# Gate and up products of a two-block model: high and low stream as one product of 512 columns

## The chip, the cores and the metric

The kernel runs on one core of one Trainium2 chip. The time is the device time in microseconds of one execution; the kernel before was timed three times. Beside the timed executions there is one profiled execution, and every row quoted here is from its trace.

## The reference, cut to what matters

The program runs two stacks of layers on 256 tokens of width 1024. What the change touches are the five dense feed-forward blocks: four of width 2816 in the first stack, and one of width 3584 in the second. Everything is fp32.

```python
def swiglu(h, w13, w2):
    gate, up = jnp.split(h @ w13, 2, axis=-1)
    return (jax.nn.silu(gate) * up) @ w2
...
        x = x + FFN_HALF * swiglu(rms_norm(x, norm_g[layer, 0]), ffn_w13[layer, 0], ffn_w2[layer, 0])
...
        x = x + FFN_HALF * swiglu(rms_norm(x, norm_g[layer, 2]), ffn_w13[layer, 1], ffn_w2[layer, 1])
...
def swiglu_2(x, w1, w3, w2):
    return (jax.nn.silu(x @ w1) * (x @ w3)) @ w2
...
        if l % 2 == 0:
            f = swiglu_2(h2, ffn_w1[j], ffn_w3[j], ffn_w2[j])
```

The layers between them (short convolution, attention, recurrences) and the mixture of experts at the end are not touched.

## The kernel before

**Weights in units.** All dense weights come from memory as a stream of units of 1 MB (128 partitions x 2048 floats), through a ring of three (`ring`, loaded by SyncE). A unit has two halves. A feed-forward block is cut into chunks of 256 hidden features, 11 chunks for width 2816 and 14 for 3584. A chunk i has three units: gate, up, down. They come in the order gate 0, up 0, gate 1, up 1, down 0, gate 2, up 2, down 1, and so on; the last two are down of the last chunk but one and down of the last.

**High and low parts.** TensorE takes a faster number format (`fp32r`, rounded). To keep fp32 precision each operand is split into a high part, the rounded value, and a low part, the rest. ScalarE makes the high part of a half unit (`half_hi`, line 1434, helper `hi`), GpSimd the low part (`half_lo`, line 622, helper `low`, weights minus high part). Both exist three times (HALVES = 3), so ScalarE may write the high part of half h+3 when TensorE is through with half h. The stream x is held as `h_hi` and `h_lo`, and the hidden activations as `hid_hi` and `hid_lo`. `products` (lines 660 to 662) then makes three matmuls for each pair of tiles: high weights x high stream, high weights x low stream, low weights x high stream, each of 256 columns (the tokens), summed in a PSUM bank.

**Gate and up, TensorE.** `gate_up` calls `split_columns` for the gate and for the up unit: two halves m of 8 k-tiles with 3 products, 48 products a unit. The halves' results stand side by side in one bank of 512 columns. `pair` names four banks, two for even and two for odd chunks, so gate and up of chunk i+1 go to other banks than those of chunk i. `down` needs `hid_ready` of its chunk, and has 48 products too.

**Hidden activations, VectorE** (`hidden`, lines 2057 to 2070): when the gate unit is done, gate times `rs_x` (the stream's norm) from the bank into `sg` (line 2058), which lets ScalarE apply silu in place (`silu`, line 1520); when the up unit is done, up times `rs_x` into `hid` (line 2061); then `sg` x `hid` (2065), the rounded copy `hid_hi` (2067), and `hid_lo` (2069), which releases `down` of the chunk. After the first chunks of a block VectorE also does work for later layers (`beside`, 4 or 5 pieces, one after each of the first chunks): norm products of the memory tokens (line 2232), rotary angles (lines 2192 to 2207) and the like.

**Order on ScalarE.** In a block ScalarE's queue has the high parts of the halves in order, each behind the wait for TensorE's half h-3, and silu of a chunk behind the high part that the up unit's end lets it write. For the last chunk, silu stands between the gate unit's and the up unit's high parts. A silu that has to wait holds up the high parts behind it.

**Names.** ffn00, ffn01, ffn10, ffn11 are the four blocks of 11 chunks, ffn2 is the one of 14. In the trace ffn00 runs up to about 205 us.

## Time and profile before

| what | value |
|---|---|
| time, median of 3 runs | 3162.09 us (3161.82 to 3164.43) |
| time of the profiled execution | 3160.58 us |
| its span, first to last instruction | 3158.8 us |
| mean granted TensorE clock | 0.996 |
| TensorE matmuls busy | 97% of the span |
| VectorE busy | 65% |
| ScalarE busy | 55% |
| GpSimd busy | 42% (until about 2120 us 63%) |
| mean HBM traffic | 223 GB/s |

The profile counts an engine as busy while any of its instructions is open; matmuls overlap one another, so a matmul's recorded duration (281 ns at 256 columns) is no measure of what it costs in a row. What it costs is the distance from one start to the next. GpSimd's 63% is its 1340.8 us over the 2121.1 us until its last instruction starts. VectorE instructions whose duration differs from one execution of the same line to the next are waiting inside the instruction: that time counts as busy.

### The profile page before, as it was taken

What the parts mean: (1) busy time and instruction counts of PE and PEld (TensorE: products, weight loads), DVE (VectorE), ACT (ScalarE), POOL (GpSimd) and SP (SyncE); (2) the same over time, 40 slices, a digit from 0 to 9 for tenths busy, and PEclk for the clock granted to TensorE, in tenths of its full rate; (3) what the DMA queues carried; (4) which work ended last, traced back from release to release, by engine and by line L of the source; (5) the groups of instructions that cost most, each with busy time, mean ns of one, the idle gap of its engine ahead of it and who ended that gap; (6) DMA issues with size and microseconds to landing.
All of it is one profiled execution on the core that took longest, in us unless ns stands there. A gap on an engine that the chain in (4) does not pass through costs nothing.

```text
span 3158.8 us, 53072 instructions
## 1 busy us (share of the span) xinstructions
PE 3077.9 (97%) x20582; PEld 2830.0 (90%) x20582; DVE 2038.7 (65%) x2122; ACT 1726.5 (55%) x2031; POOL 1340.8 (42%) x587
## 2 busy tenths in 40 slices
PE   8999999999899999999999999999999999999998
PEld 8998999998699999899999998997888888888887
DVE  8554745544434374375634651739899899999997
ACT  5443445442244344645444546447777777777775
POOL 6763777771057564397877744770000000000000
PEclk9999999999999999999999999999999999999999
DMA  6543554544154443344555433457998998998985
GB/s 251 184 172 125 187 186 174 186 173 147 67 184 182 171 149 143 120 174 180 189 184 182 180 126 136 158 200 292 349 368 341 367 355 343 375 350 341 376 341 214
DMA packets 97229, 704.28 MB, mean 223 GB/s; under 512 B 10928, under 2 KB 10928, under 8 KB 11600
## 3 DMA queue, kind: packets, MB, share of 16 engines
q1 hardware_dynamic: 96768, 700.26, 59.1%
q8 instruction: 93, 1.52, 0.2%
q10 hardware_dynamic: 288, 2.10, 0.2%
q14 instruction: 32, 0.26, 0.0%
q0 software_dynamic: 48, 0.13, 0.0%
HBM read 701.40 MB, written 1.05 MB: 222 GB/s over the span
## 4 chain that ended last, share of the span: by engine, by line
PE 82%; issue 10%; POOL 4%; DVE 3%; ACT 1%; DVEq 0%; POOLq 0%; ACTq 0%
PE bank L660 24%; PE bank L661 24%; PE bank L662 24%; POOL half_lo L622 4%; PE bank L1161 2%; PE bank L1303 1%; PE bank L807 1%; DVE expert_parts L2669 1%; PE bank L1349 1%; PE bank L1200 0%; PE bank L909 0%; PE bank L1174 0%; PE bank L1321 0%; PE bank L931 0%; PE bank L810 0%
## 5 line engine op out<-in xcount | busy, mean ns | idle before, releaser
L622 POOL TENSOR_TENSOR half_lo<-ring,half_hi 128x1024 fp32r<-128x1024 f32 x582 | 1339.9, 2309 | 781.5 <-ACT half_hi L1434 780.7
L1434 ACT ACTIVATE half_hi<-ring 128x1024 fp32r<-128x1024 f32 x582 | 615.1, 1062 | 760.0 <-PE bank L662 707.1
L660 PE MATMUL bank<-h_hi,half_hi 128*128 128x256 f32 x2928 | 830.9, 284 | 15.9 <-POOL half_lo L622 15.9
L661 PE MATMUL bank<-h_lo,half_hi 128*128 128x256 f32 x2928 | 823.0, 281 | 0.0
L662 PE MATMUL bank<-h_hi,half_lo 128*128 128x256 f32 x2928 | 822.7, 281 | 0.0
L660 PEld LDWEIGHTS bank<-h_hi,half_hi 128*128 128x128 f32 x2928 | 552.6, 189 | 23.2 <-POOL half_lo L622 15.7
L661 PEld LDWEIGHTS bank<-h_lo,half_hi 128*128 128x128 f32 x2928 | 551.6, 188 | 0.7
L662 PEld LDWEIGHTS bank<-h_hi,half_lo 128*128 128x128 f32 x2928 | 551.4, 188 | 0.0
L1896 ACT ACTIVATE expert_parts<-ring 128x1024 fp32r<-128x1024 f32 x336 | 337.4, 1055 | 109.5 <-PE bank L662 109.5
L660 PE MATMUL bank<-expert_parts,h_hi 128*128 128x512 f32 x896 | 354.4, 396 | 8.3 <-DVE expert_parts L2669 5.6
L662 PE MATMUL bank<-expert_parts,h_hi 128*128 128x512 f32 x896 | 349.4, 390 | 0.0
L660 PE MATMUL bank<-hid_hi,half_hi 128*128 128x256 f32 x992 | 280.1, 282 | 0.0
L662 PE MATMUL bank<-hid_hi,half_lo 128*128 128x256 f32 x992 | 278.6, 281 | 0.0
L2669 DVE TENSOR_TENSOR expert_parts<-ring,expert_parts 128x1024 fp32r<-128x1024 f32 x224 | 262.6, 1219 | 23.2 <-ACT expert_parts L1896 22.7
L661 PE MATMUL bank<-expert_parts,h_hi 128*128 128x512 f32 x672 | 261.8, 390 | 0.0
L661 PE MATMUL bank<-hid_lo,half_hi 128*128 128x256 f32 x928 | 260.8, 281 | 0.0
L1896 ACT ACTIVATE expert_parts<-kept 128x1024 fp32r<-128x1024 f32 x224 | 225.1, 1054 | 41.3 <-PE bank L662 39.1
L660 PEld LDWEIGHTS bank<-expert_parts,h_hi 128*128 128x128 f32 x896 | 168.3, 188 | 45.2 <-DVE expert_parts L2669 10.3
L662 PEld LDWEIGHTS bank<-expert_parts,h_hi 128*128 128x128 f32 x896 | 168.2, 188 | 35.7
L660 PEld LDWEIGHTS bank<-hid_hi,half_hi 128*128 128x128 f32 x992 | 187.0, 188 | 0.8 <-issue 0.7
L662 PEld LDWEIGHTS bank<-hid_hi,half_lo 128*128 128x128 f32 x992 | 186.8, 188 | 0.0
L2061 DVE TENSOR_TENSOR hid<-bank,rs 128x512 f32<-128x512 f32 x58 | 40.0, 689 | 214.5 <-PE bank L662 214.5
(408 smaller groups left out, 5565.3 us busy)
## 6 DMA issues: line engine op xcount, KB each, us to landing
ring<-stream SPq DMA_DIRECT2D x327, 1024.0 KB, 4.8
ring<-experts SPq DMA_DIRECT2D x168, 1024.0 KB, 6.7
kept<-experts SPq DMA_DIRECT2D x112, 1024.0 KB, 7.1
lent<-experts SPq DMA_DIRECT2D x56, 1024.0 KB, 6.9
lent<-mem ACTq DMA_DIRECT2D x2, 1024.0 KB, 6.5
con<-consts SPq DMA_DIRECT2D x1, 1505.0 KB, 11.9
kept<-x_in SPq DMA_DIRECT2D x1, 1024.0 KB, 4.8
kept<-mem SPq DMA_DIRECT2D x1, 1024.0 KB, 15.9
```

Source lines behind the costliest of these rows:

```text
L622: nc.gpsimd.tensor_tensor(half_lo[h % HALVES], by_tile(ring[:, u % RING, s * HALF:(s + 1) * HALF]), half_hi[h % HALVES].bitcast(F32), ALU. ...
L660: mm(dst, w_hi, x_hi, start=start, stop=False, skip_group_check=shared)
L661: mm(dst, w_hi, x_lo, start=False, stop=False, skip_group_check=shared)
L662: return mm(dst, w_lo, x_hi, start=False, stop=stop, skip_group_check=shared)
L807: last = mm(b[:, m * 256:m * 256 + 256], src[:, k, m * PARTS:(m + 1) * PARTS], cols, start=k == 0, stop=k == KT - 1)
L1161: last = mm(bank[4 + g][:, m * TOK:(m + 1) * TOK], w[:, (2 * g + k) * 256 + m * PARTS:(2 * g + k) * 256 + (m + 1) * PARTS], src[:, 2 * g + ...
L1303: last = mm(bank[2 + half][:, k * SLOTS:(k + 1) * SLOTS], x2[:, m, (4 * half + k) * PARTS:(4 * half + k + 1) * PARTS], onehot[:, m, :], st ...
L1349: last = nc.tensor.transpose(bank[4][:, s * SLOTS:(s + 1) * SLOTS], hid[:, i % 2, s * PARTS:(s + 1) * PARTS], C("ident"))
L1434: nc.scalar.activation(half_hi[h % HALVES], by_tile(ring[:, u % RING, s * HALF:(s + 1) * HALF]), ACT.Copy).then_inc(hi_ready, 1)
L1896: nc.scalar.activation(w_hi[u % RING][:, s * HALF:(s + 1) * HALF], expert_ring[u % BODY][:, s * HALF:(s + 1) * HALF], ACT.Copy).then_inc(m ...
L2061: v.tensor_tensor(hid[:, odd, :].rearrange("p (m t) -> p m t", m=2), two(bank[pair[odd][1]]), both(rs_x), ALU.mult).then_inc(hid_step, 1)
L2669: v.tensor_tensor(w_lo[u % RING][:, s * HALF:(s + 1) * HALF], expert_ring[u % BODY][:, s * HALF:(s + 1) * HALF], w_hi[u % RING][:, s * HAL ...
```

## The change

The two streams get one tensor, `h_set` [128, 2, 2080], so that one access pattern can read 256 columns of the high and 256 of the low stream. From chunk 2 of each block on, `wide_columns` takes the place of `split_columns`: for each k-tile one product of 512 columns (high weights x high and low stream) and one of 256 (low weights x high stream, added to the high columns). A half of a unit now fills a whole bank: columns 0 to 255 hold the sum of two of the three terms, columns 256 to 511 the third. Gate goes to `pair[0]` and up to `pair[1]` in every chunk, so TensorE waits before gate for `gate_scaled` of the chunk before, and before up for its `hid_step`.

On VectorE `scaled` replaces the two products with `rs_x` for chunks from 2 on: a `tensor_reduce` for each of the two banks adds its two parts and writes `sg` or `hid` in SBUF; then, behind a wait for the semaphore `parts_added`, a product of that tile with `rs_x` in place.

```diff
--- before.py
+++ after.py
@@ -262,7 +262,8 @@
 
         half_rows = [sb("half_hi", [PARTS, 3120], F32R), sb("half_lo", [PARTS, 3120], F32R)]
         half_hi, half_lo = ([row_tiles(a, at, 8, WROW, PARTS) for at in places] for a, places in zip(half_rows, HALF_AT))
-        h_rows = [sb("h_hi", [PARTS, 2080], F32R), sb("h_lo", [PARTS, 2048], F32R)]
+        h_set = sb("h_set", [PARTS, 2, 2080], F32R)
+        h_rows = [h_set[:, i, :] for i in range(2)]
         h_hi, h_lo = (row_tiles(a, at, KT, XROW, TOK) for a, at in zip(h_rows, H_AT))
         hid_rows = [sb("hid_hi", [PARTS, 1024], F32R), sb("hid_lo", [PARTS, 1024], F32R)]
         hid_hi, hid_lo = (row_tiles(a, at, 2, 512, 512) for a, at in zip(hid_rows, HID_AT))
@@ -340,6 +341,7 @@
         h_hi_ready = sem("h_hi_ready")
         h_split = sem("h_split")
         hid_step = sem("hid_step")
+        parts_added = sem("parts_added")
         quad_read = sem("quad_read")
         loaded = sem("loaded")
         gains_loaded = sem("gains_loaded")
@@ -673,6 +675,22 @@
                                         h_lo[:, k, :], k == 0, k == KT - 1)
                     last.then_inc(first_done if m == 0 else unit_done, 1)
 
+            def wide_columns(pair, u, r=0):
+
+                for m in range(2):
+                    w_hi, w_lo = half(u, m, r)
+                    both_parts, high_part = two(bank[pair[m]]), bank[pair[m]][:, 0:TOK]
+                    for k in range(KT):
+                        def high_weights(stop):
+                            return mm(both_parts, w_hi[:, k, :], h_set[:, :, k * XROW:k * XROW + TOK], start=k == 0, stop=stop,
+                                      skip_group_check=True)
+                        if k < KT - 1:
+                            high_weights(False)
+                        last = mm(high_part, w_lo[:, k, :], h_hi[:, k, :], start=False, stop=False, skip_group_check=True)
+                        if k == KT - 1:
+                            last = high_weights(True)
+                    last.then_inc(first_done if m == 0 else unit_done, 1)
+
             def parted(b, u, x_hi, x_lo, token_major, ready=None):
 
                 for s in range(2):
@@ -856,8 +874,11 @@
                 pair = ffn_banks(u0)
 
                 def gate_up(i, u, r=0):
-                    for s in range(2):
-                        split_columns(bank[pair[i % 2][s]], u + s, r)
+
+                    pe.wait_ge(gate_scaled, 2 * r + (h0 + i))
+                    wide_columns(pair[0], u, r)
+                    pe.wait_ge(hid_step, 6 * r + (3 * (h0 + i) - 2))
+                    wide_columns(pair[1], u + 1, r)
 
                 def down(i, u, r=0):
 
@@ -2052,14 +2073,23 @@
             def ffn(u0, nf, scale, beside=(), sums=None):
                 h0 = t.now("hid")
                 pair = ffn_banks(u0)
+                a0 = 2 * t.now("wide")
+
+                def scaled(i, odd, s, dst):
+
+                    dve.wait_ge(unit_done, ffn_unit(u0, i) + (s + 1))
+                    out = dst[:, odd, :].rearrange("p (m t) -> p m t", m=2)
+                    if type(i) is int and i < 2:
+                        return v.tensor_tensor(out, two(bank[pair[odd][s]]), both(rs_x), ALU.mult)
+                    for m in range(2):
+                        last = v.tensor_reduce(out[:, m, :], bank[pair[s][m]][:, :].rearrange("p (s t) -> p t s", s=2), AXX, ALU.add)
+                    last.then_inc(parts_added, 1)
+                    dve.wait_ge(parts_added, 2 * i + (a0 + s - 3))
+                    return v.tensor_tensor(out, out, both(rs_x), ALU.mult)
 
                 def hidden(i, odd):
-                    dve.wait_ge(unit_done, ffn_unit(u0, i) + 1)
-                    v.tensor_tensor(sg[:, odd, :].rearrange("p (m t) -> p m t", m=2), two(bank[pair[odd][0]]), both(rs_x),
-                                    ALU.mult).then_inc(gate_scaled, 1)
-                    dve.wait_ge(unit_done, ffn_unit(u0, i) + 2)
-                    v.tensor_tensor(hid[:, odd, :].rearrange("p (m t) -> p m t", m=2), two(bank[pair[odd][1]]), both(rs_x),
-                                    ALU.mult).then_inc(hid_step, 1)
+                    scaled(i, odd, 0, sg).then_inc(gate_scaled, 1)
+                    scaled(i, odd, 1, hid).then_inc(hid_step, 1)
                     dve.wait_ge(hid_step, 3 * i + (3 * h0 + 1))
                     dve.wait_ge(sg_ready, i + (h0 + 1))
                     v.tensor_tensor(hid[:, odd, :], sg[:, odd, :], hid[:, odd, :], ALU.mult).then_inc(hid_step, 1)
@@ -2076,6 +2106,7 @@
                     sums()
                 by_pairs(dve, nf, max(2, len(beside) + len(beside) % 2), hidden)
                 t.add("hid", nf)
+                t.add("wide", nf - 2)
                 for j in range(4):
                     if j < 3:
                         dve.wait_ge(pair_done, t.add("pair", 1))
```

VectorE, chunk 5 of ffn00 with what the kernel before has there (up to the release of `down`; `sg`, `hid`, `rs` as above):

```order
L2058 TENSOR_TENSOR sg<-bank,rs 128x512 [waits unit_done]
L2061 TENSOR_TENSOR hid<-bank,rs 128x512 [waits unit_done]
L2065 TENSOR_TENSOR hid<-sg,hid 128x512 [waits sg_ready,hid_step]
L2067 CAST hid_hi<-hid 128x512 [waits hid_step]
L2069 TENSOR_TENSOR hid_lo<-hid,hid_hi 128x512 [waits hid_step]
```

VectorE, chunk 5 of ffn00 in the changed kernel:

```order
L2085 TENSOR_REDUCE sg<-bank 128x256 [waits unit_done]
L2085 TENSOR_REDUCE sg<-bank 128x256
L2088 TENSOR_TENSOR sg<-sg,rs 128x512 [waits parts_added]
L2085 TENSOR_REDUCE hid<-bank 128x256 [waits unit_done]
L2085 TENSOR_REDUCE hid<-bank 128x256
L2088 TENSOR_TENSOR hid<-hid,rs 128x512 [waits parts_added]
L2095 TENSOR_TENSOR hid<-sg,hid 128x512 [waits sg_ready,hid_step]
L2097 CAST hid_hi<-hid 128x512 [waits hid_step]
L2099 TENSOR_TENSOR hid_lo<-hid,hid_hi 128x512 [waits hid_step]
```

Two instructions with one input in PSUM have become four with their only input in PSUM and two with both inputs in SBUF.

TensorE, from the gate unit's end to the up unit's start in the last chunk of ffn00, before:

```order
L660 MATMUL bank<-h_hi,half_hi 128x256
L661 MATMUL bank<-h_lo,half_hi 128x256
L662 MATMUL bank<-h_hi,half_lo 128x256
L660 MATMUL bank<-h_hi,half_hi 128x256 [waits lo_ready]
L661 MATMUL bank<-h_lo,half_hi 128x256
L662 MATMUL bank<-h_hi,half_lo 128x256
```

and in the changed kernel at the same place (`h` is `h_set`):

```order
L689 MATMUL bank<-h,half_lo 128x256 x2
L685 MATMUL bank<-h,half_hi 128x512
L685 MATMUL bank<-h,half_hi 128x512 [waits lo_ready,hid_step]
L689 MATMUL bank<-h,half_lo 128x256
L685 MATMUL bank<-h,half_hi 128x512
```

Three products a k-tile have become two, one of them of double width, and the up unit has a wait for VectorE that it did not have.

## Rows read from the trace of the kernel before

**Rows 1.** The profile's page: busy time by engine, and the chain by engine.
```profile
PE 3077.9 (97%) x20582; PEld 2830.0 (90%) x20582; DVE 2038.7 (65%) x2122; ACT 1726.5 (55%) x2031; POOL 1340.8 (42%) x587
...
PE 82%; issue 10%; POOL 4%; DVE 3%; ACT 1%; DVEq 0%; POOLq 0%; ACTq 0%
```

**Rows 2.** Timeline of VectorE in ffn2: start, duration (us), instruction, [idle before <- what ended it].
```profile
1563.77 0.69 DVE L2058 TENSOR_TENSOR sg<-bank,rs 128x512 f32<-128x512 f32 x1 [4.37 <-PE bank L662]
1569.44 0.69 DVE L2061 TENSOR_TENSOR hid<-bank,rs 128x512 f32<-128x512 f32 x1 [4.98 <-PE bank L662]
1571.05 2.30 DVE L2065 TENSOR_TENSOR hid<-sg,hid 128x512 f32<-128x512 f32 x1 [0.92 <-ACT sg L1520]
1573.39 0.43 DVE L2067 CAST hid_hi<-hid 128x512 fp32r<-128x512 f32 x1
1573.85 2.58 DVE L2069 TENSOR_TENSOR hid_lo<-hid,hid_hi 128x512 fp32r<-128x512 f32 x1
1580.81 0.69 DVE L2058 TENSOR_TENSOR sg<-bank,rs 128x512 f32<-128x512 f32 x1 [4.38 <-PE bank L662]
```

**Rows 3.** Timeline of GpSimd in the same stretch.
```profile
1570.58 2.22 POOL L622 TENSOR_TENSOR half_lo<-ring,half_hi 128x1024 fp32r<-128x1024 f32 x1 [0.64 <-ACT half_hi L1434]
1573.43 2.45 POOL L622 TENSOR_TENSOR half_lo<-ring,half_hi 128x1024 fp32r<-128x1024 f32 x1 [0.63 <-ACT half_hi L1434]
```

**Rows 4.** Timeline of TensorE in the experts: the first and the 29th of 29 products.
```profile
2295.74 0.39 PE L662 MATMUL bank<-expert_parts,h_hi 128*128 128x512 f32 x1
...
2302.09 0.39 PE L660 MATMUL bank<-expert_parts,h_lo 128*128 128x512 f32 x1
```

**Rows 5.** One line each: duration min/median/max in ns, first and last start.
```profile
L2100 DVE TENSOR_REDUCE small<-hid x12: 685/686/687, 246.3 to 1853.8; 128x2 f32<-128x512 f32 x12
...
L2624 DVE TENSOR_REDUCE sq_sum<-kept x1: 2926/2926/2926, 2124.4 to 2124.4; 128x256 f32<-128x1536 f32 x1
...
L2697 DVE TENSOR_REDUCE rt<-bank x1: 167/167/167, 2139.6 to 2139.6; 128x8 f32<-128x16 f32 x1
...
L2065 DVE TENSOR_TENSOR hid<-sg,hid x58: 691/2282/2300, 31.6 to 1706.6; 128x512 f32<-128x512 f32 x58
...
L2061 DVE TENSOR_TENSOR hid<-bank,rs x58: 674/692/693, 30.7 to 1705.8; 128x512 f32<-128x512 f32 x58
```

**Rows 6.** Timeline of VectorE at the end of ffn00.
```profile
193.35 0.69 DVE L2061 TENSOR_TENSOR hid<-bank,rs 128x512 f32<-128x512 f32 x1 [4.97 <-PE bank L662]
194.08 0.69 DVE L2065 TENSOR_TENSOR hid<-sg,hid 128x512 f32<-128x512 f32 x1
194.81 2.31 DVE L2067 CAST hid_hi<-hid 128x512 fp32r<-128x512 f32 x1
197.15 0.69 DVE L2069 TENSOR_TENSOR hid_lo<-hid,hid_hi 128x512 fp32r<-128x512 f32 x1
```

**Rows 7.** Timeline of GpSimd at the end of ffn00.
```profile
194.50 2.34 POOL L622 TENSOR_TENSOR half_lo<-ring,half_hi 128x1024 fp32r<-128x1024 f32 x1 [0.62 <-ACT half_hi L1434]
197.34 2.56 POOL L622 TENSOR_TENSOR half_lo<-ring,half_hi 128x1024 fp32r<-128x1024 f32 x1 [0.51 <-ACT half_hi L1434]
200.18 2.21 POOL L622 TENSOR_TENSOR half_lo<-ring,half_hi 128x1024 fp32r<-128x1024 f32 x1 [0.27 <-ACT half_hi L1434]
```

**Rows 8.** Timeline of VectorE in ffn00: where chunks 2, 3, 4 and 5 begin.
```profile
58.26 0.68 DVE L2058 TENSOR_TENSOR sg<-bank,rs 128x512 f32<-128x512 f32 x1
...
75.09 0.69 DVE L2058 TENSOR_TENSOR sg<-bank,rs 128x512 f32<-128x512 f32 x1
...
91.87 0.68 DVE L2058 TENSOR_TENSOR sg<-bank,rs 128x512 f32<-128x512 f32 x1
...
102.63 0.69 DVE L2058 TENSOR_TENSOR sg<-bank,rs 128x512 f32<-128x512 f32 x1 [2.01 <-PE bank L662]
```

**Rows 9.** Timeline of VectorE in ffn2: where chunk 2 begins.
```profile
1519.45 0.69 DVE L2058 TENSOR_TENSOR sg<-bank,rs 128x512 f32<-128x512 f32 x1
```

**Rows 10.** Timeline of VectorE in ffn10: up of chunk 3.
```profile
575.71 0.69 DVE L2061 TENSOR_TENSOR hid<-bank,rs 128x512 f32<-128x512 f32 x1 [3.71 <-PE bank L662]
```

## The prediction

> **What bounds the kernel now.** I read the page first. TensorE is busy for 97% of the span and has 82% of the chain that ended last; VectorE has 3% of it, at 65% busy [rows 1]. Next I read the timelines of a feed-forward block in its steady part. There VectorE begins a chunk's gate at 1563.77 us and the next one's at 1580.81 us [rows 2]. That is 17.04 us for the chunk's 144 products, 118.3 ns each, and VectorE sits idle 4.4 and 5.0 us a chunk until TensorE ends a unit. So TensorE sets the pace, and what is saved on it in a steady chunk is saved in full, as long as the others keep up. At 2.4 GHz, the granted level, 256 columns take 106.7 ns; 11.6 ns of a product are not columns.
>
> **What one wide product saves.** The experts already run products of 512 columns: 28 steps in 6.35 us, 226.8 ns each [rows 4]. A k-tile costs 3 x 118.3 = 354.9 ns now and 226.8 + 118.3 = 345.1 ns then, 9.8 ns less. If a wide product had the narrow one's 11.6 ns beside its 213.3 ns of columns, it would be 11.7 ns less; if it cost as much as two narrow ones, nothing. I take 9.8, since that row has the same width and format. Its columns lie in one piece and the new ones in two; no row shows whether that matters, and it is why zero stays a bound. Wide chunks are 4 x 9 + 12 = 48, each with 2 units x 2 halves x 8 k-tiles = 32 k-tiles: 1536 x 9.8 ns = **15 us gained** (bounds 0 and 18). The number of matmuls falls by a third in these units, but their columns stay the same, and columns are what TensorE pays for.
> The Trainium skill (TensorE: Matmul & The Clock Gate, Back-to-back issue gap) gives a gap of N/2.4 + 2.5 ns; by it the wide product would take 216 ns and the k-tile would save 20 ns, an estimate of 31 us for the whole. The trace's 226.8 ns and 118.3 ns do not follow that rule. Taken as a rival it would end at -31 + 30 = -1 us, beside (b) below; by the row of 512 columns I give it 1 in 100, and it is counted in (b).
>
> **What it adds on VectorE.** For each gate or up unit one instruction with its input in PSUM (0.69 us) becomes two reductions of a bank and a product with both inputs in SBUF. A reduction of 512 elements takes 686 ns (L2100) [rows 5], also with GpSimd at work. That one reads SBUF in one piece; the new one reads PSUM with a step of 256 elements and writes 256 sums. Two rows are near: from PSUM with such a step, 16 elements to 8 sums in 167 ns (L2697) [rows 5], no sign of a penalty; from SBUF, 1536 elements to 256 sums in 2926 ns (L2624) [rows 5], 1.8 ns an element after some 0.15 us, which would make 1.08 us. I take 0.69 us, since the source is PSUM, and keep 1.08 as the bound. Two in a row overlap a little: they end 1.3 us after they start.
>
> The product is what costs. L2061, from PSUM, never takes over 693 ns. L2065, from SBUF and SBUF, takes 691 ns at best and 2282 ns at the median [rows 5]. The timelines show why: it starts at 1571.05 and ends at 1573.35, and GpSimd's subtraction, begun at 1570.58, ends at 1572.80 [rows 2, 3]. A product with two inputs in SBUF stands still until GpSimd's instruction ends, and ends 0.55 us after it. The other way round GpSimd waits too: 2.45 us beside the cast against 2.22. So each of the two new products costs 0.69 us free, and up to 2.6 us behind GpSimd. A chunk's added VectorE time is 4 x 0.62 - 2 x 0.62 = 1.2 us for the reductions, and twice 0.66 to 2.6 us: 2.5 to 6.4 us.
>
> **Where that is hidden.** In a steady chunk it is. Counting from the gate unit's end, ScalarE and GpSimd have taken the next half by +1.2 us, the product with `rs_x` comes at +1.4, waits until +3.4 and ends at +3.95. The gate bank is wanted again only after up (5.5 us) and down (5.7 us), at +11.2. After up, the chain of the two `rs_x`-side instructions, 2065, 2067 and 2069 takes 8 to 10.6 us, and `down` of the chunk is 5.7 + 5.5 + 5.5 = 16.7 us away. GpSimd has 6 x 2.2 us of its own and at most 5 x 0.55 us of VectorE's in a chunk of 16.7 us. Nothing waits.
>
> **Where it is not: the last chunk of each block.** There `down` of the chunk before is all that lies between the last up unit and the last `down`. In ffn00 the last up unit ends at about 193.28 us; `down` 9 takes 48 x 118.3 ns = 5.68 us, to 198.96; `hid_lo` is ready at 197.84 [rows 6]. The cover is 1.1 us. There the silu product came 0.69 us long, between two GpSimd instructions, and only the cast waited. Now, from the up unit's end: reductions until +1.36; GpSimd takes its instruction at +1.2 (194.50 less 193.28) [rows 7] and the product with `rs_x` ends at +3.95. Then GpSimd's next comes at +4.06 [rows 7]. If the silu product slips in ahead of it, it ends at +4.7, the cast at +7.05, `hid_lo` at +7.8: `down` is held 2.1 us. If every one of the four has to let a GpSimd instruction by, the first ends at +3.0 to +3.95 and three rounds of 2.3 to 2.6 us follow (L2067 and L2069 show both lengths [rows 2, 6]): `hid_lo` at about +10.6, held 4.9 us. I take 4.6, near the upper end: silu of the last chunk stands ahead of the up unit's high parts on ScalarE, it now waits 3.95 us instead of 0.8 after the gate's end, so GpSimd gets its halves late and works without a pause just there. Five blocks: **23 us lost** (bounds 10.5 and 24.5).
>
> **And chunks 2 to 4 of ffn00.** VectorE has the rotary angles there. It starts chunk 5 at 102.63 us, just behind TensorE [rows 8]; counting back 3 x 17.02 us TensorE ended the gates of chunks 2, 3 and 4 at 51.5, 68.5 and 85.5, and VectorE took them at 58.26, 75.09 and 91.87 [rows 8]: 6.8, 6.6 and 6.3 us late, without a pause between. Late was free, since the other pair of banks was there. Now gate 4+1 wants the bank of gate 4. Allowed is 11.2 us less the time of scaling itself (2.0 to 3.95): 7.3 to 9.2 us late. Chunks 2 and 3 add 2.5 to 6.4 us each, TensorE arrives 0.6 us sooner: chunk 4 would be 6.3 + 0.6 + 5 to 12.8 = 11.9 to 19.7 us late, so TensorE stands 2.7 to 12.4 us in all. While it stands GpSimd has no work and VectorE goes fast, so I take **7 us lost**. In the other blocks the pieces are shorter: in ffn10 VectorE stands idle for 3.7 us between gate and up with such a piece behind it [rows 10], which about covers a chunk's added work; ffn2 starts chunk 2 late by 6.9 us (1519.45 [rows 9] against a gate's end at 1563.70 - 3 x 17.04 = 1512.6), but is on time again soon [rows 2]. I take no loss there.
>
> **Sum.** -15 + 23 + 7 = +15 us. The profiled execution took 3160.58 us at a span of 3158.8, the median of the runs is 3162.09, 1.5 above it; I put the sum on the median: **3177 us**.
>
> **Rivals.** What a measurement can tell from no change here is 0.2%, 6 us.
> (a) The sum above, slower: chance 0.55, its own range 3169 to 3186.
> (b) The stalls are small: VectorE's products slip between GpSimd's instructions at the ends (10.5 us) and in ffn00 (2.7 us): -15 + 13 = -2, 3160 us. For it speaks that L2065 at 194.08 did just that; against it that the product comes 0.2 us after GpSimd has started. Chance 0.16.
> (c) Faster: the whole gain stays, 3147 us. It takes a chain of at most 5.7 us after the last up unit, which four instructions free of any wait would do (1.36 + 0.7 + 0.7 + 0.45 + 0.7 = 3.9), and one wait too (5.8, nearly). If GpSimd's lateness at the last chunk leaves such a hole, this decides. Chance 0.13.
> (d) The reductions take 1.08 us, by the SBUF row. Then each chunk is 1.6 us longer; steady chunks still hide it, but ffn00 loses some 10 us more, and ffn2, late at chunk 2 [rows 9], and the other blocks with such pieces lose some 15 together: 3202 us. Chance 0.1. The Trainium skill (SBUF — State Buffer, Door 1: The DMA port swizzle) states that PSUM is read in lines of two fp32 values and that patterns not in one piece are slowed; it says so of matmuls, and the row of 16 elements doesn't show it.
> (e) The change doesn't do what it says: the wide product with its columns in two pieces costs two narrow ones, no gain, all of the loss: 3192 us. Chance 0.06.
>
> **How the numbers follow.** (a) with (b) reach from 3158 to 3186; the upper bound goes to (e), 3196, with a few us for the unknown in ffn00. (c) and (d) are left out at either side. Slower by over 0.2%: (a), (d), (e), 0.71; within: most of (b), 0.15; faster: (c) and a little of (b), 0.14.
>
> **What would show it.** Each step has its rows: starts of TensorE's products in a wide half 227 and 118 ns apart (8 k-tiles in 2.76 us); steady chunks 16.7 us apart; the reductions at 0.69 us; the product with `rs_x` at some 2.6 us in the steady part; a pause of TensorE of 4 to 5 us ahead of each block's last `down`, five times, released by `hid_lo`; pauses in ffn00 between 75 and 110 us, released by the product with `rs_x` or by GpSimd, whose halves come late because silu held ScalarE. Wrong would be the forecast if those pauses are under 2 us, if the reductions take over 0.9 us, or if a wide product takes less than 220 ns.

## The result, and the profile after

| | before | after |
|---|---|---|
| median | 3161.95 us (3161.01 to 3164.43, 4 runs) | 3209.12 us (3203.66 to 3209.54, 4 runs) |
| profiled execution | 3160.58 us | 3209.52 us |
| its span | 3158.8 us | 3207.7 us |
| granted clock | 0.996 | 0.989 |

The ratio is 1.0147, 95% interval 1.0135 to 1.0159: slower, as forecast, but by 47 us where 15 were forecast, and outside the range that ended at 3196.

The page of the changed kernel, with the rows that answer to [rows 1] and the two groups of products that matter (busy us, mean ns of one, idle time ahead of them and what ended it):

```profile
PE 3107.4 (97%) x19046; PEld 2772.1 (86%) x19046; DVE 2345.3 (73%) x2314; ACT 1726.5 (54%) x2031; POOL 1352.3 (42%) x587
...
PE 81%; issue 10%; POOL 5%; DVE 3%; ACT 1%; DVEq 0%; POOLq 0%; ACTq 0%
...
L685 PE MATMUL bank<-h,half_hi 128*128 128x512 f32 x1536 | 534.5, 396 | 5.2 <-DVE sg L2088 3.6
...
L662 PE MATMUL bank<-hid_hi,half_hi 128*128 128x256 f32 x992 | 284.1, 286 | 19.7 <-DVE hid_lo L2099 19.7
```

TensorE's share of the chain has hardly moved, and VectorE's 307 us of added work have not put it on the chain. What the page shows of the loss is in the idle times: 19.7 us in which `down` waited for `hid_lo`, and 3.6 of the wide products' 5.2 us, in which they waited for `sg`. The first product row says 1536 wide products, as counted.

**A steady chunk.** VectorE's timeline in ffn2, which answers to [rows 2], and GpSimd's beside it, which answers to [rows 3]:

```profile
1595.44 2.65 DVE L2088 TENSOR_TENSOR sg<-sg,rs 128x512 f32<-128x512 f32 x1
1599.73 1.29 DVE L2085 TENSOR_REDUCE hid<-bank 128x256 f32<-128x512 f32 x2 [1.64 <-PE bank L685]
1601.06 2.59 DVE L2088 TENSOR_TENSOR hid<-hid,rs 128x512 f32<-128x512 f32 x1
1603.77 2.69 DVE L2095 TENSOR_TENSOR hid<-sg,hid 128x512 f32<-128x512 f32 x1
1606.49 0.43 DVE L2097 CAST hid_hi<-hid 128x512 fp32r<-128x512 f32 x1
1606.95 2.58 DVE L2099 TENSOR_TENSOR hid_lo<-hid,hid_hi 128x512 fp32r<-128x512 f32 x1
1611.03 1.29 DVE L2085 TENSOR_REDUCE sg<-bank 128x256 f32<-128x512 f32 x2 [1.50 <-PE bank L685]
...
1627.93 1.29 DVE L2085 TENSOR_REDUCE sg<-bank 128x256 f32<-128x512 f32 x2 [1.49 <-PE bank L685]
```

```profile
1600.88 2.22 POOL L624 TENSOR_TENSOR half_lo<-ring,half_hi 128x1024 fp32r<-128x1024 f32 x1 [0.61 <-ACT half_hi L1455]
1603.71 2.20 POOL L624 TENSOR_TENSOR half_lo<-ring,half_hi 128x1024 fp32r<-128x1024 f32 x1 [0.62 <-ACT half_hi L1455]
```

The product with `rs_x` begins at 1601.06, just behind GpSimd's 1600.88, and ends at 1603.65, 0.55 us after GpSimd's 1603.10; the next one begins at 1603.77 behind GpSimd's 1603.71 and ends 0.55 us after it too. VectorE and GpSimd take turns, but VectorE still has idle time (1.64 and 1.50 us) each time it waits for a unit, so nothing is late. The chunk lasts 1627.93 - 1611.03 = 16.90 us, against 17.04 before and 16.7 forecast: 0.14 us gained a chunk where the sum has 0.31.

**Why so little.** TensorE's timeline in a wide half (the first row holds the last wide product of one half and the first of the next):

```profile
1607.77 0.63 PE L685 MATMUL bank<-h,half_hi 128*128 128x512 f32 x2
1608.24 0.28 PE L689 MATMUL bank<-h,half_lo 128*128 128x256 f32 x1
1608.36 0.40 PE L685 MATMUL bank<-h,half_hi 128*128 128x512 f32 x1
1608.60 0.28 PE L689 MATMUL bank<-h,half_lo 128*128 128x256 f32 x1
1608.71 0.40 PE L685 MATMUL bank<-h,half_hi 128*128 128x512 f32 x1
1608.95 0.28 PE L689 MATMUL bank<-h,half_lo 128*128 128x256 f32 x1
1609.06 0.40 PE L685 MATMUL bank<-h,half_hi 128*128 128x512 f32 x1
```

The starts of the wide products lie 0.35 us apart. Over all of them, from the starts in the trace, a wide product is 233.2 ns from the next start and a narrow one 118.2 ns: 351.4 ns a k-tile against 354.9 before. That is 3.5 ns gained instead of 9.8, and 1536 x 3.5 = 5 us instead of 15.

**A block's end.** VectorE at the end of ffn00, which answers to [rows 6], and GpSimd there, [rows 7]:

```profile
199.56 1.29 DVE L2085 TENSOR_REDUCE hid<-bank 128x256 f32<-128x512 f32 x2 [1.75 <-PE bank L685]
200.89 1.38 DVE L2088 TENSOR_TENSOR hid<-hid,rs 128x512 f32<-128x512 f32 x1
202.30 2.58 DVE L2095 TENSOR_TENSOR hid<-sg,hid 128x512 f32<-128x512 f32 x1
204.92 2.29 DVE L2097 CAST hid_hi<-hid 128x512 fp32r<-128x512 f32 x1
207.24 2.54 DVE L2099 TENSOR_TENSOR hid_lo<-hid,hid_hi 128x512 fp32r<-128x512 f32 x1
```

```profile
199.51 9.73 POOL L624 TENSOR_TENSOR half_lo<-ring,half_hi 128x1024 fp32r<-128x1024 f32 x4 [2.24 <-ACT half_hi L1455]
```

GpSimd takes four halves without a pause, and every one of VectorE's four waits behind one of them. `hid_lo` is there at 209.78, 10.2 us after the reductions began. TensorE ran out of work before that:

```profile
204.95 0.27 PE L664 MATMUL bank<-hid_hi,half_lo 128*128 128x256 f32 x1
209.84 0.58 PE L662 MATMUL bank<-hid_hi,half_hi 128*128 128x256 f32 x1 [4.61 <-DVE hid_lo L2099]
210.22 0.42 PE L663 MATMUL bank<-hid_lo,half_hi 128*128 128x256 f32 x1
210.43 0.41 PE L664 MATMUL bank<-hid_hi,half_lo 128*128 128x256 f32 x1
210.65 0.41 PE L662 MATMUL bank<-hid_hi,half_hi 128*128 128x256 f32 x1
```

The pause is 4.9 us from start to start. Behind it the products come 0.21 us apart, not 0.118: the clock is at its lower level. The windows show it (time, PE, PEld, DVE, ACT and POOL busy, granted clock, DMA share, GB/s):

```profile
205.00:209.40 4.40, 0.22 (x2) 0.02 (x1) 4.37 (x2) 1.06 (x1) 4.24 (x2) 1.00 0.50 166
209.40:212.80 3.40, 2.96 (x14) 2.96 (x15) 0.38 (x1) 0.00 (x0) 0.00 (x0) 0.50 0.51 212
...
721.30:724.80 3.50, 3.21 (x15) 3.21 (x16) 0.23 (x1) 0.00 (x0) 0.00 (x0) 0.51 0.90 300
1103.60:1107.10 3.50, 3.50 (x19) 3.50 (x18) 0.00 (x0) 0.00 (x0) 0.00 (x0) 0.51 0.63 262
1745.30:1748.80 3.50, 3.49 (x16) 3.49 (x17) 0.00 (x0) 0.00 (x0) 0.00 (x0) 0.51 0.39 164
```

The grant falls to half (1.2 GHz) late in a pause or at most 1.1 us behind it, and the products of these windows take twice their time. The fifth pause, in ffn01, has its fall too, at 520.0. The pauses are 4.9, 5.0, 3.1, 3.1 and 5.0 us, 21 in all. By the trace's record of the clock the lower level holds for 29.7 us in 6 stretches before and for 71.7 us in 14 after.

**ffn00, chunks 3 to 5.** TensorE stands before gate 4 and gate 5 for the bank that VectorE has not read yet. The first of them:

```profile
79.65 0.27 PE L664 MATMUL bank<-hid_hi,half_lo 128*128 128x256 f32 x1
82.15 0.50 PE L685 MATMUL bank<-h,half_hi 128*128 128x512 f32 x1 [2.23 <-DVE sg L2088]
```

The three pauses in ffn00 between 79 and 106 us are 2.5, 1.6 and 1.2 us from start to start: 5.3 us.

**Where nothing was changed.** The experts' products of 512 columns are the same instructions in the same order. Their rows before and after (duration min/median/max):

```profile
L660 PE MATMUL bank<-expert_parts,h_hi x896: 389/389/504, 2145.6 to 3125.2; 128*128 128x512 f32 x180
```

```profile
L662 PE MATMUL bank<-expert_parts,h x1344: 387/393/505, 2182.1 to 3189.4; 128*128 128x512 f32 x192
```

They take 4 ns longer, and from start to start 231.2 ns instead of 227.2 at the mean. There are 4032 of them, so this is 16 us, a third of the whole loss, in a part of the program that the change doesn't name. What it did change there is where tensors lie: `h_set` is 128 bytes longer than the two tensors that it replaces, and everything declared behind it lies 128 bytes further on. For 3584 of these products the columns come from `expert_parts`, which lies behind `h_set`; they went from 227.3 to 231.6 ns. For the other 448 they come from `half_lo`, which lies ahead of it, and whose distance to the tiles in `h` is unchanged; they went from 226.7 to 228.1 ns at the mean, and not up at all at the median (227 and 226).

### The profile page after: what moved, and what is told of

Same layout as the page of the kernel before. It is cut to its first block, busy times and chain, and to the rows that moved or that the text cites. A ratio compares the mean times of both kernels' runs of the same rounds, so it can differ in the third digit from the quotient of the medians.

```text
span 3207.7 us, 50314 instructions
## 1 busy us (share of the span) xinstructions
PE 3107.4 (97%) x19046; PEld 2772.1 (86%) x19046; DVE 2345.3 (73%) x2314; ACT 1726.5 (54%) x2031; POOL 1352.3 (42%) x587
## 4 chain that ended last, share of the span: by engine, by line
PE 81%; issue 10%; POOL 5%; DVE 3%; ACT 1%; DVEq 0%; POOLq 0%; ACTq 0%
PE bank L662 19%; PE bank L663 19%; PE bank L664 18%; PE bank L685 10%; PE bank L689 5%; POOL half_lo L624 5%; PE bank L1182 2%; PE bank L1324 1%; PE bank L825 1%; PE bank L1370 1%; PE bank L1342 1%; PE bank L1221 0%; PE bank L930 0%; PE bank L1195 0%; PE bank L952 0%
## 5 line engine op out<-in xcount | busy, mean ns | idle before, releaser
L685 PE MATMUL bank<-h,half_hi 128*128 128x512 f32 x1536 | 534.5, 396 | 5.2 <-DVE sg L2088 3.6
L662 PE MATMUL bank<-expert_parts,h 128*128 128x512 f32 x1344 | 534.9, 398 | 4.4 <-DVE expert_parts L2700 2.2
L664 PE MATMUL bank<-expert_parts,h 128*128 128x512 f32 x1344 | 528.5, 393 | 0.0
L662 PE MATMUL bank<-h,half_hi 128*128 128x256 f32 x1392 | 400.3, 288 | 15.1 <-POOL half_lo L624 15.1
L689 PE MATMUL bank<-h,half_lo 128*128 128x256 f32 x1536 | 400.6, 281 | 0.0
L664 PE MATMUL bank<-h,half_lo 128*128 128x256 f32 x1392 | 392.3, 282 | 0.0
L663 PE MATMUL bank<-h,half_hi 128*128 128x256 f32 x1392 | 392.3, 282 | 0.0
L663 PE MATMUL bank<-expert_parts,h 128*128 128x512 f32 x896 | 353.0, 394 | 0.0
L685 PEld LDWEIGHTS bank<-h,half_hi 128*128 128x128 f32 x1536 | 279.8, 189 | 59.3 <-issue 4.0
L662 PEld LDWEIGHTS bank<-expert_parts,h 128*128 128x128 f32 x1344 | 253.0, 188 | 62.9 <-DVE expert_parts L2700 6.8
L664 PEld LDWEIGHTS bank<-expert_parts,h 128*128 128x128 f32 x1344 | 252.6, 188 | 58.7
L662 PE MATMUL bank<-hid_hi,half_hi 128*128 128x256 f32 x992 | 284.1, 286 | 19.7 <-DVE hid_lo L2099 19.7
L689 PEld LDWEIGHTS bank<-h,half_lo 128*128 128x128 f32 x1536 | 289.4, 188 | 14.8
L662 PEld LDWEIGHTS bank<-h,half_hi 128*128 128x128 f32 x1392 | 263.7, 189 | 22.0 <-POOL half_lo L624 14.6
L663 PEld LDWEIGHTS bank<-h,half_hi 128*128 128x128 f32 x1392 | 263.5, 189 | 0.7
L664 PEld LDWEIGHTS bank<-h,half_lo 128*128 128x128 f32 x1392 | 263.4, 189 | 0.0
```

What stands on the lines that cost most here:

```text
L662: mm(dst, w_hi, x_hi, start=start, stop=False, skip_group_check=shared)
L663: mm(dst, w_hi, x_lo, start=False, stop=False, skip_group_check=shared)
L664: return mm(dst, w_lo, x_hi, start=False, stop=stop, skip_group_check=shared)
L685: return mm(both_parts, w_hi[:, k, :], h_set[:, :, k * XROW:k * XROW + TOK], start=k == 0, stop=stop, skip_group_check=True)
L689: last = mm(high_part, w_lo[:, k, :], h_hi[:, k, :], start=False, stop=False, skip_group_check=True)
```

## The experiments

All ratios are against the kernel before on the same chip; its median was 3160.57 to 3161.83 us in the four sessions.

### e1: the kernel before, with its tensors where the change puts them

```diff
-        h_rows = [sb("h_hi", [PARTS, 2080], F32R), sb("h_lo", [PARTS, 2048], F32R)]
+        h_rows = [sb("h_hi", [PARTS, 2080], F32R), sb("h_lo", [PARTS, 2080], F32R)]
```

> The kernel before, with the tensor h_lo 32 floats longer and nothing else: hid_hi and all tensors behind it move by 128 bytes a partition, as they do in the changed kernel. In the changed kernel the experts' products of 512 columns, which the change does not touch, follow each other at 231.2 ns instead of 227.2 (4032 of them, 16 us). Theory 'addresses': this kernel has 231 ns there as well and takes 3162 + 12 to 18 = 3174 to 3180 us. Rival 'the wide products tire the chip or the clock': it stays at 227 ns and 3162 us.

3177.34 us (3172.07 to 3177.78), ratio 1.0044 [1.0027, 1.0061]. The kernel before is 15.5 us slower for 128 unused bytes, and the products show it:

```profile
L660 PE MATMUL bank<-expert_parts,h_hi x896: 387/393/505, 2150.3 to 3142.4; 128*128 128x512 f32 x180
```

### e2: the changed kernel, everything moved by 128 bytes the other way

`expert_parts` is back at its address of before; the ring, the halves of weights and `h_set` stand 128 bytes lower than in any other run.

```diff
-        sb("align", [PARTS, 480])
+        sb("align", [PARTS, 448])
```

> The changed kernel, with the unused tensor ahead of everything 32 floats shorter: hid_hi and all behind it stand at the addresses they had before the change; the ring, the halves of weights and h_set stand 128 bytes lower than before the change. Theory 'addresses': the experts' products are back at 227 ns and the kernel takes 3209 - 12 to 16 = 3193 to 3197 us; whether the new product of 512 columns (233.2 ns in the changed kernel, 226.8 was forecast) goes to 227 too says if its extra is its two pieces or also the addresses; with it 3184. Rival 'not the addresses': 3209 us.

3208.53 us (3206.09 to 3210.04), ratio 1.0148 [1.0131, 1.0165]: as the changed kernel. The experts' products stay at 231.2 ns. So it isn't an address by itself.

### e5: the changed kernel with 128 bytes of pad behind `h_set`

```diff
         h_hi, h_lo = (row_tiles(a, at, KT, XROW, TOK) for a, at in zip(h_rows, H_AT))
+        sb("pad", [PARTS, 32])
         hid_rows = [sb("hid_hi", [PARTS, 1024], F32R), sb("hid_lo", [PARTS, 1024], F32R)]
```

> The changed kernel with 32 unused floats behind h_set. hid_hi and all behind it then stand 256 bytes a partition above their addresses of before, where the change moved them by 128. Moving the ring, the halves and h_set along (the run before this one) left the experts' products at 231.2 ns, so the absolute address is not it. Theory 'distance': what counts is the distance between the stationary operand (in h_set) and the moving one (expert_parts), in steps of 256 bytes; products are back at 227.2 ns, 3209 - 15 = 3193 to 3195 us. Rival: any shift away from the addresses of before costs the same, 231 ns and 3209 us.

3194.3 us (3192.56 to 3197.38), ratio 1.0104 [1.0087, 1.012]: 15 us come back, and the experts' products are at 227.2 ns again.

```profile
L663 PE MATMUL bank<-expert_parts,h x1344: 388/389/794, 2183.5 to 3178.4; 128*128 128x512 f32 x192
```

The tiles in `h` are one operand of these products and `expert_parts`, declared behind the pad, the other. The experts' tiles in `h` begin 32 floats into the high row and at the start of the low row. By the sizes declared, in the kernel before these two places are 24576 and 16384 bytes ahead of `expert_parts`, both a multiple of 256 bytes, and in e5 they are again such a multiple; in the changed kernel, in e1 and in e2 they are 128 bytes off. The distance decides, not the place. Wide products stay at 233.4 ns. That says nothing of addresses for them: their operands, in `half_hi` and `h_set`, both lie ahead of the pad and stand where they stood.

### e4: the last chunk of each block as before the change

Its gate and up products are narrow again, and VectorE scales them in one step; all other chunks from 2 on stay wide.

```diff
+                    if type(i) is int and i == nf - 1:
+                        split_columns(bank[pair[0][0]], u)
+                        pe.wait_ge(hid_step, 3 * (h0 + i) - 2)
+                        split_columns(bank[pair[1][0]], u + 1)
+                        return
...
+                    if type(i) is int and i == nf - 1:
+                        return v.tensor_tensor(out, two(bank[pair[s][0]]), both(rs_x), ALU.mult)
```

> The changed kernel, but each block's last chunk makes its gate and up as before the change (products of 256 columns, two factors from PSUM), in the banks of the changed kernel. Theory 'block ends': the five pauses of 3.1 to 5.0 us (21 us in all) ahead of the last down go, and with them most of the falls of TensorE's clock just behind them (1.7 to 3.4 us each): 3209 - 21 - 5 to 10 = 3178 to 3183 us. Rival 'the pause moves': VectorE or GpSimd is late for another reason, and the pauses only get shorter by the 1.2 us of the reductions, 3203 us.

3180.51 us (3178.98 to 3181.22), ratio 1.0058 [1.0041, 1.0075]: 28.6 us less than the changed kernel. The end of ffn00 on VectorE is that of [rows 6] again:

```profile
199.44 0.69 DVE L2090 TENSOR_TENSOR hid<-bank,rs 128x512 f32<-128x512 f32 x1 [4.97 <-PE bank L664]
200.17 0.69 DVE L2102 TENSOR_TENSOR hid<-sg,hid 128x512 f32<-128x512 f32 x1
200.89 2.32 DVE L2104 CAST hid_hi<-hid 128x512 fp32r<-128x512 f32 x1
203.25 0.69 DVE L2106 TENSOR_TENSOR hid_lo<-hid,hid_hi 128x512 fp32r<-128x512 f32 x1
```

All five pauses are gone, those in ffn00 are as they were (2.5, 1.6 and 1.2 us). The pauses were 21 us; the other 7 to 8 us fit the clock, whose lower level holds for 50.6 us here against 71.7 us: 21 us less at half speed, in part of which TensorE would have stood anyway. No run separates the clock from the pauses.

### e3b: no product with two inputs in SBUF

The banks are scaled where they are, then the reductions write `sg` and `hid`. That is more work, not less: a unit's product with `rs_x` has become two of the same size, so a chunk has two instructions more. (Another variant, with the sums written back into the bank so that no instruction is added, has no time: its sums would lie over values that the same instruction still has to read.)

```diff
                     for m in range(2):
-                        last = v.tensor_reduce(out[:, m, :], bank[pair[s][m]][:, :].rearrange("p (s t) -> p t s", s=2), AXX, ALU.add)
+                        last = v.tensor_tensor(two(bank[pair[s][m]]), two(bank[pair[s][m]]), both(rs_x), ALU.mult)
                     last.then_inc(parts_added, 1)
                     dve.wait_ge(parts_added, 2 * i + (a0 + s - 3))
-                    return v.tensor_tensor(out, out, both(rs_x), ALU.mult)
+                    for m in range(2):
+                        last = v.tensor_reduce(out[:, m, :], bank[pair[s][m]][:, :].rearrange("p (s t) -> p t s", s=2), AXX, ALU.add)
+                    return last
```

> The changed kernel with the order on VectorE turned round: first each of a unit's two banks is multiplied with rs_x in place, in PSUM, then the two reductions add its halves and write sg or hid. Four instructions where the change has three, none with two inputs in SBUF. Theory 'port': all four take 0.69 us whatever GpSimd does; the chain behind the last up unit is 4.6 - 0.7 + 2.7 = 6.5 us against 5.7 us of cover, so the five pauses (3.1 to 5.0 us in the changed kernel) are about 1 us or, where one more instruction meets GpSimd, 2 to 3; 3209 - 12 to 25 = 3184 to 3197 us. Rival 'length': more instructions hold down longer, 3209 to 3215 us.

3185.19 us (3180.19 to 3187.12), ratio 1.0079 [1.0062, 1.0095], 24 us less than the changed kernel. All 192 products have one input in PSUM, and none waits for GpSimd; at the end of ffn00:

```profile
L2085 DVE TENSOR_TENSOR bank<-bank,rs x192: 681/690/700, 53.4 to 1710.5; 128x512 f32<-128x512 f32 x192
```

```profile
196.36 1.30 DVE L2085 TENSOR_TENSOR bank<-bank,rs 128x512 f32<-128x512 f32 x2 [3.02 <-PE bank L685]
197.69 1.29 DVE L2089 TENSOR_REDUCE hid<-bank 128x256 f32<-128x512 f32 x2
199.01 1.23 DVE L2097 TENSOR_TENSOR hid<-sg,hid 128x512 f32<-128x512 f32 x1
200.28 0.43 DVE L2099 CAST hid_hi<-hid 128x512 fp32r<-128x512 f32 x1
200.75 2.56 DVE L2101 TENSOR_TENSOR hid_lo<-hid,hid_hi 128x512 fp32r<-128x512 f32 x1
```

Four instructions take 2.6 us together where two reductions and one product took 2.7 to 4.0, one round with GpSimd drops out, and the pauses ahead of `down` shrink to 1.6 or 1.7 us each. It is the turn with GpSimd that costs, not the number of VectorE's instructions. As expected before the run, the time fell into 3184 to 3197 us; the pauses are longer than the 1 us or so expected.

### e6: high and low stream of a k-tile side by side

The 512 moving columns of a wide product lie in one piece; the experts' operands keep the distance of before.

```diff
-        h_set = sb("h_set", [PARTS, 2, 2080], F32R)
-        h_rows = [h_set[:, i, :] for i in range(2)]
-        h_hi, h_lo = (row_tiles(a, at, KT, XROW, TOK) for a, at in zip(h_rows, H_AT))
+        h_set = sb("h_set", [PARTS, 4128], F32R)
+        h_rows = [h_set[:, 0:2080], h_set[:, 2080:4128]]
+        h_both = h_set[:, 0:4096].rearrange("p (k s t) -> p k s t", k=KT, s=2)
+        h_hi, h_lo = h_both[:, :, 0, :], h_both[:, :, 1, :]
```

> The changed kernel with the high and low part of each k-tile side by side, so that the wide product reads its 512 columns in one piece of 2 KB; all other tensors stand where they stood before the change. Theory 'two pieces': the wide product goes from 233.2 ns to the experts' 227 (1536 x 6 ns = 9 us), the experts' own products are back at 227.2 ns (15.5 us): 3209 - 25 = 3182 to 3186 us. Rival 'weights': the wide product's extra comes from its weights (rows of 130 floats in half_hi), it stays at 233 ns and only the experts gain, 3192 to 3195 us.

3197.53 us (3196.93 to 3199.17), ratio 1.0115 [1.0098, 1.0132], and wide products 232.7 ns apart. The doubt that the prediction had, columns in two pieces, is not what makes them dear. The time lies outside both ranges that stood before the run (3182 to 3186 and 3192 to 3195 us); 3 us over e5, for which no cause is shown.

### e7 and e9: weight rows 128 floats apart instead of 130

e7 is e5 with this edit, e9 the kernel before with it.

```diff
-WROW, XROW, SROW = PARTS + 2, TOK + 0, SLOTS + 0
+WROW, XROW, SROW = PARTS, TOK + 0, SLOTS + 0
```

> The kernel with the pad (3194 us), and the rows of the weight halves 128 floats apart instead of 130 (WROW). The experts' products of 512 columns run at 227.2 ns with stationary rows 128 apart, the new wide product at 233.4 with 130, in one piece (232.6) or in two. Theory 'weight rows': the wide product goes to 227 to 229 ns, 1536 x 5 ns = 8 us less, if the products of 256 columns keep their 118 ns: 3186 us. Rival: the rows were spaced by 130 because the products of 256 columns need it; these slow down (to 120 or more: 12000 x 2 ns = 24 us more), 3210 us or above, whatever the wide one does.

> The kernel before, with the rows of the weight halves 128 floats apart instead of 130. It says what the products of 256 columns make of it without the change. By theory 'weight rows matter to the wide product alone' 3162 us and 118.2 ns; by the rival of the run with both 120 ns or more, and 3162 + 24 = 3186 us or above.

e7: 3242.4 us (3240.96 to 3244.67), ratio 1.0255 [1.024, 1.0271]; wide products at 233.0 ns at the mean, so the row distance of 130 by itself isn't the cause either. The 48 us over e5 come from elsewhere, and e9 shows 32 of them without one wide product: 3193.39 us (3190.4 to 3193.44), ratio 1.0102 [1.0086, 1.0117]. GpSimd's line before, and in e9 (duration min/median/max):

```profile
L622 POOL TENSOR_TENSOR half_lo<-ring,half_hi x582: 2166/2208/4267, 9.6 to 2121.1; 128x1024 fp32r<-128x1024 f32 x194
```

```profile
L622 POOL TENSOR_TENSOR half_lo<-ring,half_hi x582: 2342/2435/4797, 9.6 to 2151.4; 128x1024 fp32r<-128x1024 f32 x194
```

The instruction reads `half_hi` and writes `half_lo`, both with the new distance. 0.23 us a half at the median is little, but VectorE's turns get as much longer (the silu product 2.47 us instead of 2.28), and GpSimd has only 0.6 us to spare a half [rows 3]. TensorE's waits bear it out: for `half_lo` it waits 33.6 us instead of 18.2, ahead of the products of line 920, for `hid`, 10.4 instead of 3.7, and for `hid_lo` of the feed-forward blocks 6.7 us where the kernel before has no such wait; that is 29 of the 32 us. Both theories had put the effect on TensorE, and both were wrong there: its narrow products are at 117.6 ns in e9.

**What the mean of 233 ns hides.** The weights of a half lie in the first, middle or last third of `half_hi` and `half_lo`, in turn. In ffn00 the gate unit's second half uses the last third, in the other blocks the up unit's first half does. From the starts in e7's trace, mean ns from a wide product to the next start:

| e7 | k-tile 0 | 1 | 2 | 3 | 4 | 5 | 6 | 7 |
|---|---|---|---|---|---|---|---|---|
| ffn00, gate, second half, last third | 237.3 | 235.2 | 227.1 | 230.7 | 227.0 | 230.8 | 226.8 | 230.8 |
| ffn2, up, first half, last third | 237.4 | 235.0 | 225.8 | 230.0 | 225.8 | 230.0 | 225.8 | 230.9 |
| ffn2, gate, second half, middle third | 234.8 | 234.2 | 234.2 | 234.3 | 234.2 | 234.2 | 234.3 | 230.0 |

The price of a wide product is not one number. The row of the last third goes with that third from one half of the chunk to another, while the same half of the chunk in ffn2, with the middle third, has another row. In the last third, k-tiles 2, 4 and 6 are as cheap as the experts' products, and with the narrow product behind it such a k-tile takes 344.8 ns: the gain forecast. In e5, with rows 130 floats apart, the places run from 227.6 to 239.4 ns. So the price of the wide product, too, depends on where its weights lie. The third is not all of it (in e7 the first third has other values under gate than under up), the rule is not known, and no run placed the tensors so that all wide products are cheap.

### e8: what the runs point to, together

e5's pad, e3b's order, and narrow products in chunks 2 to 5 of ffn00 and in the last chunk of every block; 39 chunks stay wide.

> All that the runs so far point to in one kernel: the pad behind h_set, rs_x multiplied in PSUM before the reductions, and the chunks as before the change where VectorE has no time (chunks 2 to 5 of ffn00, the last of each block); 39 of the 58 chunks stay wide. Theory 'sum of three': addresses (15.5 us), pauses and clock at the block ends (28 us) and ffn00's 5 us are all that the change cost; what is left is the wide product's gain of 32 x 3.4 ns = 0.11 us a chunk, 39 x 0.11 = 4 us: 3157 to 3160 us. Rival 'something else is left': 3165 us or more.

3160.78 us (3159.28 to 3163.44, 11 runs), ratio 1.0000 [0.9991, 1.0009]. No pause at the block ends or in ffn00 is left, the experts' products are at 227.2 ns and the wide ones at 233.3. All of the 47 us have been taken back, and nothing is left of a gain: 39 x 32 k-tiles x 3.5 ns would be 4 us, and the two medians of that session differ by 0.6, just outside the 3157 to 3160 us expected. The clock may have taken the rest: its lower level holds for 47.2 us in the trace of e8 and for 29.7 us in that of the kernel before. That was not tried apart.

### e10 and e11: wide products behind one another

e10 is e5, e11 is e8, with the products of a half in another order.

```diff
                         if k < KT - 1:
                             high_weights(False)
-                        last = mm(high_part, w_lo[:, k, :], h_hi[:, k, :], start=False, stop=False, skip_group_check=True)
-                        if k == KT - 1:
+                        else:
+                            for j in range(KT):
+                                mm(high_part, w_lo[:, j, :], h_hi[:, j, :], start=False, stop=False, skip_group_check=True)
                             last = high_weights(True)
```

> The changed kernel with the 128 bytes of pad, and in each wide half the products in another order: seven wide ones, then the eight narrow ones with low weights, then the last wide one (before: wide and narrow by turns). The same products on the same data. Open is why a wide product is 233 ns from the next start here and 227.2 ns in the experts. Theory 'turns': a wide product followed by a narrow one, whose low weights come from another tensor, costs 6 ns more than one followed by another wide one. Then seven of eight wide products come at 227 ns, 1344 x 6 ns = 8 us less than the padded kernel's 3194.3 us: some 3186 us. Rival 'feed-forward': the 6 ns are there whatever follows (weights made fresh by ScalarE in half_hi and read while h streams, other engines at work on SBUF); the wide products stay at 232 to 234 ns and the time at 3192 to 3196 us.

> The version put together before (pad, scaling in PSUM, narrow products in chunks 2 to 5 of ffn00 and in the last chunk of each block: 3160.78 us, as fast as the kernel before), now with the wide halves in the same new order. 39 wide chunks are 1248 wide products. Theory 'turns': 1092 x 6 ns = 6.5 us less, some 3154 us, faster than the kernel before by 0.2%. Rival 'feed-forward': 3159 to 3162 us, the same.

e10: 3188.61 us (3187.88 to 3195.49), ratio 1.0093 [1.0078, 1.0109]. Its time lies between the two theories, but the starts decide: a wide product followed by a wide one is 232.5 ns from the next start, one followed by a narrow one 231.7. The theory of turns falls. With the order the k-tile costs 1 ns less (350.6), 1.5 us in all; the other 4 us may be the clock, whose lower level holds for 54.8 us against 78.7 in e5, but that was not tried apart. e11: 3158.44 us (3157.76 to 3163.4, 11 runs), ratio 0.9995 [0.9986, 1.0004]: the fastest version here, inside neither range expected, and still not to be told from the kernel before.

## Why the prediction was right in direction and wrong in size

| term of the sum | forecast | measured |
|---|---|---|
| wide products | -15 us | -5 us (351.4 against 354.9 ns, 1536 times) |
| five block ends | +23 us | +21 us of pauses, 28.6 with what came back in e4 |
| ffn00 | +7 us | +5.3 us of pauses |
| experts' products, by the distance of tensors | not there | +15 to 16 us (e1, e5) |
| sum | +15 us | +44 us of 47 |

The last 3 us are not assigned; the lower clock also holds in places away from the block ends.

**The step that failed** is the price of the wide product. The prediction took "9.8, since that row has the same width and format", and named one doubt, the columns in two pieces. The product costs 233.2 ns at the mean, not 226.8, and the term is 5 us instead of 15. e6, e7 and e10 changed the two pieces, the distance of the weight rows and the narrow neighbour, and the mean stayed at 232.4 to 233.0 each time. What stands behind the mean is the place of the weights: in e7 single places cost 225.7 to 227.6 ns and others up to 237.6, by the third of `half_hi` and the k-tile. So a row of the same width from a stage whose tiles lie otherwise was no price for this one. Why a place is cheap or dear is not settled. That ScalarE has just written the weights is no answer by itself, since that holds for the cheap places too. That GpSimd is at work beside these products and idle beside the experts' was not tried apart.

**Two costs were not in the sum at all.** The first is the addresses. The diff showed `h_lo` growing from 2048 to 2080 floats, and the prediction read it as part of the access pattern; that it moves every tensor behind it was not asked, and it cost 15 to 16 us, as much as the whole forecast. The second is the clock behind a pause. The sum priced a pause at its length, 4.6 us; with the fall behind it e4 got back 5.7 for each.

**What held.** Steady chunks hide all of VectorE's added work. The reductions take 681 ns at the median, which ends rival (d), and the product with `rs_x` 2.58 us:

```profile
L2085 DVE TENSOR_REDUCE sg<-bank x96: 673/681/693, 58.4 to 1730.0; 128x256 f32<-128x512 f32 x96
```

The block ends went as worked out for the case that "every one of the four has to let a GpSimd instruction by": `hid_lo` 10.2 us after the unit against 10.6 forecast. Only in ffn10 and ffn11 the pause was 3.1 us, between the two cases. The turn with GpSimd as its reason is shown by e3b, the place by e4. ffn00 stood 5.3 us against 7. Of the rivals, (e) came nearest, since the product kept only a third of its gain. That its 3192 us is close to e5's 3194.3, the changed kernel with the experts' distance of before, is partly luck: (e) has no gain and no clock, and its reason, the two pieces, fell with e6. (b) and (c) fell with the first pause. The Trainium skill's rule (TensorE: Matmul & The Clock Gate, Back-to-back issue gap) would have the wide product at 216 ns; by 233.2 ns it is further off than by the experts' row, and nothing here speaks for more than the 1 in 100 it was given. Its "31 us", though, came from setting that 216 ns against the trace's 118.3 ns for the narrow product. With the same rule on both sides (109.2 ns for the narrow one) the estimate is 2.5 ns a k-tile, 4 us in all, which is close to the 3.5 ns and 5 us measured, though both products cost more than the rule says.

## What to carry to other kernels

- Price an edit of a declaration too: a tensor that grows moves all that follow it, and the products that read two of them can change their price far from the edit. Adding the same bytes to the kernel before, with nothing else, tells this apart in one run.
- Before VectorE work is added behind a matmul, look for the last piece of each stage, where the cover ends; leave the old form there, and read from PSUM what has a choice, since here products with two inputs in SBUF took turns with GpSimd (up to 2.66 us) and those with one in PSUM did not (0.69 us).
- A row of the same shape in another stage doesn't fix a price. With a gain of 10 ns in 350 the bounds matter more than the value between them. When a mean comes out odd, sort it by the place of the operands before looking for a cause that acts on all.

## What the runs showed of the hardware that was not expected

- TensorE's 512-column products in the experts are 227.2 ns apart with their two operands a multiple of 256 bytes from one another, and 231.2 ns with 128 bytes more (before and e5; after, e1 and e2). Only these two remainders were run. The 448 of them with columns from `half_lo`, whose distance never changed, stay at 226 to 227 ns at the median.
- TensorE's wide products in the feed-forward blocks are 225.7 to 237.6 ns from the next start in e7, by the place of their weights: the means over all, 232.4 to 233.4 ns in every run, hide it.
- Each of the five pauses of TensorE of 3.1 to 5.0 us brought the grant down to 0.5 for 3.4 us or more; ahead of the one in ffn00 it was 1.00.
- GpSimd's 1024-element subtraction takes 2.21 us at the median with its rows in `half_hi` and `half_lo` 130 floats apart, and 2.44 us with rows 128 apart (before and e9).
- A reduction over PSUM with a step of 256 elements takes 681 ns for 512 elements, about as one in a single piece in SBUF does (686 ns, [rows 5]). A reduction over PSUM in one piece was not run, so what the step alone costs is not shown.
